# Swapping which engine makes two weight remainders at the three poolings of a float32 diffusion backbone

## The chip, the cores and the metric

One core of one Trainium2 chip. The metric is the device time of one execution, in microseconds (us). A change is judged against the median of several executions of the kernel before.

## What the kernel computes

One step of a two-layer backbone over 1152 tokens of width 1024: 128 context tokens and 1024 latent tokens. Layer 0 mixes tokens by a bidirectional recurrence, layer 1 by pooling. After each mixer comes a SwiGLU feed-forward with hidden width 2816. Cut to what matters here:

```python
def pool_mixer(h, pool_w, pool_b, pool_scale):      # windows 2, 4, 8, 16; four groups of 256 channels
    pooled = stack([centred_window_mean(groups[gi], win) - groups[gi] for gi, win in enumerate(POOL_WINDOWS)])
    y = einsum('btgc,gcd->btgd', pooled, pool_w)     # four 256 x 256 matrices
    return (y + pool_b) * pool_scale

def swiglu(h, w_in, w_out):
    gate, up = split(h @ w_in, 2)
    return (silu(gate) * up) @ w_out

x = x + g1 * rms_norm(mixer(h), post_g)              # then the same around swiglu
```

## The kernel before

**High and low parts.** Matmuls run in a rounded float32 format (`fp32r`). To keep precision every operand is split into a rounded high part and a low part (the remainder), and each product is three matmuls: high by high, low moving by high weight, high moving by low weight (`product`, L1042). Activations lie with channels on the partitions and tokens along the free dimension, in three groups of 384 tokens (0, 1, 2; in the last steps of layer 0 they are 392, 384 and 376).

**Weights.** They come in granules of 1 MiB (128 x 2048 floats). The SP queue loads them in a fixed order into two buffers `raw[q % 2]` (`load`, L980). A load may only start when the granule two places ahead of it in the order has been used up, that is when its low part is made: it waits for `ready(w)`, a count on `w_lo_pool` or on `w_lo_dve`, whichever engine makes that low part. ScalarE makes the high part by a copy (`split_hi`, L1488) into one of three slots `w % 3`, for which it waits until TensorE has finished with the granule three before. The low part, `raw - w_hi`, is made by GpSimd in one instruction (`split_lo`, L2665), or by VectorE in one (L2210) or in two halves of 1024 columns (`split_lo_half`, L2217). `ON_POOL` and `ON_DVE` list which granule is whose, `HALVES` after which of VectorE's additions the halves come, `AFTER_POOL` the granules whose low part VectorE makes whole behind a pooling step's additions.

**Steps.** The feed-forward runs in steps. A step has a block of 256 hidden channels (granules gate, up and down) and one to three token groups. For each group TensorE makes two gate and two up products, each 24 matmuls, then for each group eight down products (m = 0 to 7) of six matmuls. VectorE adds each down product to `y` (`ffn_add`, L2485), which frees its PSUM bank. In a step's first group the eight products use banks 4, 5, 0, 1, 4, 5, 4, 5. So product 4 waits for addition 0, product 5 for addition 1, product 6 for addition 4 and product 7 for addition 5. In a later group they alternate between banks 4 and 5. In layer 1, where a group has nothing to add to yet (`FRESH`), ScalarE copies the product to `y` instead (`copy_fresh`, L1808).

**The poolings.** Layers overlap: while TensorE does feed-forward steps of one group, the other engines do norms, windows and splits of another. In three steps (`POOL_AFTER`) TensorE makes, right after the down products, the eight pooling products of a group (`pool_out`), six matmuls each, into banks 4, 5, 2, 3, 4, 5, 2, 3. Product 0 waits for bank 4, product 1 for bank 5 and so for the last down product to be taken out. The first pooling is that of group 0, after a layer 0 step with group 2 alone. The second is that of group 1, after layer 1's step 1 with group 0 alone. The third is that of group 2, after layer 1's step 6 with groups 0 and 1, where group 1's down products are fresh and so taken out by ScalarE.

In these steps the load order is: down of the step, pooling weights, gate, up and down of the next step. The pooling weights and the next up share one raw buffer, the two downs and the next gate the other. `next_granules` gives the three granules [pooling, gate, up] whose splits are made there. ScalarE makes the high parts of pooling and gate one after the other behind the last hidden split, and the high part of up later. In the third pooling that comes, in ScalarE's order, between the copies of group 1's down products 6 and 7.

**Order.** Every engine's order is fixed while the program is built, by a planner (`feed_forward_work`, `planned`): each piece gets a due time `t + something` with an assumed cost, and chain work (norms, windows, pre-norm splits) is fitted between. On the chip engines then wait for semaphores only. Before, the pooling low part is made by VectorE in halves after down additions 3 and 4 of the step's last group, and the gate's by GpSimd, planned at t + 9.0. On top GpSimd waits there for the pooling low part (`pool.wait_ge(*ready(WEIGHT["pool", ...]))` in its `ffn_step`).

Of the kernel before, what the change touches and what calls it, by code (L numbers as in the profile page):

```python
# [104 lines left out]
POOL_AFTER = {(0, SNAKE + 11): 0, (1, 1): 1, (1, 6): 2}  # L105
# [12 lines left out]
def own(layer, s):  # L118

    return own(layer, s - 1) if s and STEPS[layer][s - 1][0] == STEPS[layer][s][0] else s  # L120
# [34 lines left out]
WEIGHT = {item: w for w, item in enumerate(i for i in STREAM if i[0] != "mod")}  # L155
# [229 lines left out]
def places(t):  # L385

    return [t + k / KT * AT_PRODUCT["gate"] for k in PLACES]
# [6 lines left out]
def next_granules(layer, s):  # L394

    if last_own(layer, s) != s:
        return []
    later = [WEIGHT[i] for i in STREAM[Q["down", layer, own(layer, s)] + 1:] if i[0] != "mod"]
    return later[:3 if (layer, s) in POOL_AFTER else 2]


SPLIT_HI, SPLIT_LO, SMALL, TAKE, FOLD = 2.0, 4.6, 0.3, 1.2, 1.0
# [7 lines left out]
def feed_forward_work():  # L410


    work, hooks = [], []
    for i, n in enumerate(W_OUTS):
        hooks += places(AT_WOUT[i])
        work.append(("ACT", ("take", n), AT["out", n], TAKE))
    for w, t in J1_SPLITS.items():
        low = ("DVE", 2.2) if w in DVE_SPLITS else ("POOL", SPLIT_LO)
        work += [("ACT", ("split", w), t, SPLIT_HI), (low[0], ("split", w), t + SPLIT_HI, low[1])]
    for g, t in ((1, MIXED_T[0]), (2, MIXED_T[1])):  # L420
        for part, (t0, t1) in enumerate(MIXED_PARTS):
            work += [("ACT", ("mixed", g, part), t + part * 1e-3, 0.45 * (t1 - t0)),
                     ("DVE", ("mixed", g, part), t + 0.5 + part * 1e-3, 0.5 * (t1 - t0))]
    for layer in range(2):
        for s in range(len(STEPS[layer])):
            groups = STEPS[layer][s][1]
            t = AT["gate", PAIR[layer, s, groups[0], 0]] - AT_PRODUCT["gate"]
            if own(layer, s) == s:
                w = WEIGHT["down", layer, s]
                t += DOWN_LATER if (layer, s) == (0, 0) else 0.0  # L430
                low = ("DVE", 2.2) if w in LAST_SPLITS else ("POOL", SPLIT_LO)
                work += [("ACT", ("split", w), t, SPLIT_HI), (low[0], ("split", w), t + SPLIT_HI, low[1])]
            if (layer, s) == (0, 1):
                work.append(("DVE", ("mod", -1), AT["gate", PAIR[layer, s, groups[0], 0]] + 0.4, MOD_SUM))
            for g in groups:
                for j in range(HB):
                    k = PAIR[layer, s, g, j]
                    t = AT["up", k]
                    for at in (AT["gate", k] - AT_PRODUCT["gate"], AT["gate", k]):
                        hooks += places(at) if at < FIRST_END or at >= LAST_BEGIN else [at]  # L440
                    one = FIRST_DVE if not FIRST_END <= t < LAST_BEGIN else OP["DVE"]
                    work += [("ACT", ("silu", k), AT["gate", k], OP["ACT"]), ("DVE", ("mul", k), t, one),
                             ("ACT", ("hi", k), t + 0.8, OP["ACT"]), ("DVE", ("lo", k), t + 1.6, one)]
                    if k in SUM_AFTER_PAIR:
                        work.append(("DVE", ("mod", k), t + 2.4, MOD_SUM))
                    if k in (COEFS_AFTER, LAST_COEFS_AFTER):
                        work.append(("DVE", ("coefs", k), t + 2.4, COEFS))
            for w in next_granules(layer, s):
                i = next_granules(layer, s).index(w)
                at = LATE_UP if w in AFTER_POOL else 1.5 + SPLIT_HI * i  # L450
                work.append(("ACT", ("split", w), t + at, SPLIT_HI))
                if w in HALVES:
                    for half, (g, m) in enumerate(HALVES[w]):
                        work.append(("DVE", ("split", w, half), AT["out", OUT[layer, s, g, m]] + 0.75, 1.1))
                elif w in AFTER_POOL:
                    work.append(("DVE", ("split", w), t + at + SPLIT_HI, 2.2))
                else:
                    before = [v for v in next_granules(layer, s)[:i] if v in ON_POOL]
                    at = 9.0 if (layer, s) in POOL_AFTER else 1.5 + SPLIT_HI + SPLIT_LO * len(before)
                    work.append(("POOL", ("split", w), t + at, SPLIT_LO))  # L460
            outs = [(n, True) for g in groups for n in range(OUT[layer, s, g, 0], OUT[layer, s, g, KT - 1] + 1)]
            if (layer, s) in POOL_AFTER:
                outs += [(OUT["pool", POOL_AFTER[layer, s], m], False) for m in range(KT)]
            for i, (n, added) in enumerate(outs):
                if not 0 < i < 4 or AT["out", n] >= LAST_BEGIN:
                    hooks.append(AT["out", n] - AT_PRODUCT["out"])
                if n in FRESH:
                    work.append(("ACT", ("add", n), AT["out", n], OP["ACT"]))
                elif added:
                    work.append(("DVE", ("add", n), AT["out", n], FIRST_DVE if not FIRST_END <= AT["out", n] < LAST_BEGIN else OP["DVE"]))  # L470
    return work, hooks


def planned():

    work, hooks = feed_forward_work()
    due, busy = {}, {"DVE": [], "ACT": [], "POOL": []}
    for engine, what, t, cost in sorted(work, key=lambda x: x[2]):  # L480
# [191 lines left out]
def halves():  # L672


    places, late = {}, []
    for layer in range(2):
        for s, (b, groups) in enumerate(STEPS[layer]):
            later = next_granules(layer, s)
            if (layer, s) in POOL_AFTER:
                places[later[0]] = [(groups[-1], 3), (groups[-1], 4)]  # L680
                late.append(later[2])
            elif later and later[0] in LAST_SPLITS:
                for w, g in zip(later, groups):
                    places[w] = [(g, 3), (g, 5)]
            elif later and len(groups) == 1 and (layer, s) != (0, 0):
                places[later[1]] = [(groups[-1], 5), (groups[-1], 7)]
    return places, late


HALVES, AFTER_POOL = halves()  # L690
DVE_SPLITS = [*[WEIGHT["w_out", i] for i in range(2, 6)], WEIGHT["gate", 0, 0], WEIGHT["up", 0, 0]]
ON_DVE = sorted([0, 4, 5, 6, 7, 8, 9, *DVE_SPLITS, *HALVES, *AFTER_POOL, LAST_SPLITS[-1]])
# [3 lines left out]
def program(nc, a, scratch_x, scratch_h, consts, outs):  # L696
    ctx = ExitStack()
    at = [(nc.sbuf_base + 31) // 32 * 32]
# [72 lines left out]
    with ctx:  # L771
# [110 lines left out]
        def ready(w):  # L882

            return (w_lo_dve, ON_DVE.index(w) + 1) if w in ON_DVE else (w_lo_pool, ON_POOL.index(w) + 1)
# [1767 lines left out]
        def _(pool):  # L2652
# [7 lines left out]
            def split_lo(w):  # L2660

                item = next(x for x, n in WEIGHT.items() if n == w)
                q = Q[item]
                pool.wait_ge(w_hi_ready, w + 1)
                pool.tensor_tensor(w_lo[:, slot(w), :], raw[:, q % 2, :], w_hi[:, slot(w), :].bitcast(F32),  # L2665
                                   ALU.subtract).then_inc(w_lo_pool, 1)
# [32 lines left out]
            z, s, s2, t = lam[:, 1, :], lam[:, 3, :], lam[:, 4, :], lam[:, 5, :]  # L2699
# [35 lines left out]
            def ffn_step(layer, s, upto):  # L2735
                for w in ([WEIGHT["down", layer, s]] if own(layer, s) == s else []) + next_granules(layer, s):
                    if w in ON_POOL:
                        upto(DUE["POOL", "split", w])
                        if (layer, s) in POOL_AFTER and w != WEIGHT["down", layer, s]:
                            pool.wait_ge(*ready(WEIGHT["pool", POOL_AFTER[layer, s]]))  # L2740
                        split_lo(w)

            def first_norms(g):
# [21 lines left out]
            for layer in range(2):  # L2765
                for s in range(len(STEPS[layer])):
                    ffn_step(layer, s, upto)
# [117 lines left out]
```

## Time and profile before

| | us |
|---|---|
| median of 3 executions | 2267.19 |
| lowest and highest | 2266.12, 2271.28 |
| the profiled execution, its own time | 2266.86 |
| its span, first to last instruction | 2265.1 |
| mean granted TensorE clock over the span | 0.997 of full |
| TensorE busy | 2231.6 |
| VectorE, ScalarE, GpSimd busy | 1374.7, 884.2, 713.9 |

The profiled execution takes 1.76 us outside its span, and is 0.33 us under the median. In the views that follow, times count from the start of the span. A row of a timeline has start, duration, engine, line, operation, written tile and read tiles, shape and count. In square brackets stands how long the engine had been idle before it and what ended that. PE is TensorE, DVE VectorE, ACT ScalarE, POOL GpSimd, SPq the queue that issues the weight loads.

### The profile page before, as it was taken

To read this page: it belongs to the slowest core of one execution; us is meant where nothing else is said; L and a number is where in the kernel's file an instruction comes from. 1 tells how busy PE (TensorE), PEld (TensorE's weight loads), DVE (VectorE), ACT (ScalarE), POOL (GpSimd) and SP (SyncE) were. 2 spreads that over 40 slices of the span, in tenths; PEclk is the share of its full clock that TensorE was granted. 3 is DMA by queue.
4 is the path that set the end of the run, shared out by engine and by line. 5 is a ranking of instruction groups with operands and counts; after the bars stand their busy time and mean duration, and the time that the engine had idled before them with its cause. 6 is when DMAs were issued, how large, how long until landed. Compare 5 with 4: busy or idle time off the path is not lost.

```text
span 2265.1 us, 31519 instructions
## 1 busy us (share of the span) xinstructions
PE 2231.6 (99%) x12816; PEld 2174.0 (96%) x12816; DVE 1374.7 (61%) x2288; ACT 884.2 (39%) x1226; POOL 713.9 (32%) x310
## 2 busy tenths in 40 slices
PE   8999999999999999999999999999999999999998
PEld 4988899999999999999999998999999999999998
DVE  6589855768757656533476687888365244443246
ACT  4587863344111111232353545654443323111134
POOL 3500021542121021332553545542353334121232
PEclk9999999999999999999999999999999999999999
DMA  9323233341433233433343454352343143321323
GB/s 306 120 76 106 96 129 138 127 152 63 134 109 125 94 98 112 132 129 103 112 140 122 150 171 136 130 198 80 124 155 131 56 135 126 112 75 56 102 94 121
DMA packets 211697, 276.12 MB, mean 122 GB/s; under 512 B 4776, under 2 KB 194784, under 8 KB 211040
## 3 DMA queue, kind: packets, MB, share of 16 engines
q1 hardware_dynamic: 183056, 224.36, 30.1%
q10 hardware_dynamic: 26768, 40.30, 5.1%
q0 software_dynamic: 1728, 9.44, 1.0%
q8 instruction: 101, 1.65, 0.3%
q14 instruction: 44, 0.36, 0.0%
HBM read 245.76 MB, written 28.32 MB: 121 GB/s over the span
## 4 chain that ended last, share of the span: by engine, by line
PE 85%; DVE 6%; issue 3%; ACT 2%; POOL 2%; DMA 1%; SPq 0%; ACTq 0%; POOLq 0%; DVEq 0%
PE bank L1042 82%; PE bank L1072 1%; DVE y L2142 1%; PE bank L1097 1%; POOL acc L2682 1%; POOL w_lo L2665 1%; ACT w_hi L1488 1%; DMA mod_stage<-in_l_mod_w 0%; DMA raw<-in_l_ffn_w_out 0%; DVE hid_lo L2465 0%; DVE pool_sum L2551 0%; DVE w_lo L2217 0%; PE bank L1117 0%; DVE y L2127 0%; DVE y L2485 0%
## 5 line engine op out<-in xcount | busy, mean ns | idle before, releaser
L1042 PE MATMUL bank<-mv_hi,w_hi 128*128 128x384 f32 (+2 forms) x2736 | 925.4, 338 | 7.6 <-ACT y L1808 4.1
L1042 PE MATMUL bank<-mv_lo,w_hi 128*128 128x384 f32 (+2 forms) x2736 | 918.4, 336 | 0.0
L1042 PE MATMUL bank<-mv_hi,w_lo 128*128 128x384 f32 (+2 forms) x2736 | 918.2, 336 | 0.0
L2665 POOL TENSOR_TENSOR w_lo<-raw,w_hi 128x2048 fp32r<-128x2048 f32 x106 | 491.4, 4641 | 1167.3 <-ACT w_hi L1488 1099.6
L1042 PEld LDWEIGHTS bank<-mv_hi,w_hi 128*128 128x128 f32 x2736 | 515.2, 188 | 14.0 <-issue 8.7
L1042 PEld LDWEIGHTS bank<-mv_lo,w_hi 128*128 128x128 f32 x2736 | 515.3, 188 | 0.8
L1042 PEld LDWEIGHTS bank<-mv_hi,w_lo 128*128 128x128 f32 x2736 | 515.1, 188 | 0.0
L1488 ACT ACTIVATE w_hi<-raw 128x2048 fp32r<-128x2048 f32 x159 | 299.6, 1908 | 393.1 <-DMA raw<-in_l_ffn_w_out 219.5
L1042 PE MATMUL bank<-hid_hi,w_hi 128*128 128x384 f32 (+2 forms) x1056 | 361.5, 342 | 6.4 <-DVE hid_lo L2465 3.1
L2485 DVE TENSOR_TENSOR y<-y,bank 128x384 f32<-128x384 f32 (+2 forms) x480 | 258.6, 553 | 160.3 <-PE bank L1042 160.3
L1042 PE MATMUL bank<-hid_hi,w_lo 128*128 128x384 f32 (+2 forms) x1056 | 355.7, 337 | 0.0
L1042 PE MATMUL bank<-hid_lo,w_hi 128*128 128x384 f32 (+2 forms) x1056 | 355.5, 337 | 0.0
L2462 DVE TENSOR_TENSOR hid<-hid,bank 128x384 f32<-128x384 f32 (+2 forms) x132 | 72.9, 552 | 446.6 <-PE bank L1042 446.4
L1800 ACT ACTIVATE hid_hi<-hid 128x384 fp32r<-128x384 f32 (+2 forms) x132 | 69.3, 525 | 413.9 <-DVE hid L2462 413.4
L1042 PEld LDWEIGHTS bank<-hid_hi,w_hi 128*128 128x128 f32 x1056 | 198.4, 188 | 14.2 <-DVE hid_lo L2465 5.2
L1042 PEld LDWEIGHTS bank<-hid_lo,w_hi 128*128 128x128 f32 x1056 | 198.5, 188 | 1.1
L1042 PEld LDWEIGHTS bank<-hid_hi,w_lo 128*128 128x128 f32 x1056 | 198.4, 188 | 0.0
L2039 DVE SCALAR_TENSOR_TENSOR mod_sum_norms<-raw,cond,mod_sum_norms 128x256 f32<-128x256 f32 x420 | 168.8, 479 | 0.0
L1793 ACT ACTIVATE hid<-bank 128x384 f32<-128x384 f32 (+2 forms) x132 | 64.4, 488 | 247.8 <-PE bank L1042 247.3
L2682 POOL TENSOR_TENSOR acc<-acc,wide 128x384 f32<-128x384 f32 (+2 forms) x124 | 138.3, 1115 | 20.8 <-ACT wide L1498 13.1
L2465 DVE TENSOR_TENSOR hid_lo<-hid,hid_hi 128x384 fp32r<-128x384 f32 (+2 forms) x132 | 102.3, 775 | 68.7 <-ACT hid_hi L1800 68.3
L2217 DVE TENSOR_TENSOR w_lo<-raw,w_hi 128x1024 fp32r<-128x1024 f32 x72 | 109.0, 1515 | 3.0 <-ACT w_hi L1488 2.8
(163 smaller groups left out, 1831.5 us busy)
## 6 DMA issues: line engine op xcount, KB each, us to landing
raw<-in_l_ffn_w_in SPq DMA_DIRECT2D x92, 1024.0 KB, 5.1
raw<-in_l_ffn_w_out SPq DMA_DIRECT2D x46, 1024.0 KB, 4.9
raw<-in_l_mod_w SPq DMA_DIRECT2D x42, 1024.0 KB, 5.1
residual<-y ACTq DMA_DIRECT2D x10, 1536.0 KB, 6.9
x_old<-residual ACTq DMA_DIRECT2D x10, 1536.0 KB, 7.0
raw<-in_l_w_in SPq DMA_DIRECT2D x8, 1024.0 KB, 5.5
mod_stage<-in_l_mod_w SPq DMA_DIRECT2D x6, 1024.0 KB, 12.3
raw<-in_l_w_out SPq DMA_DIRECT2D x6, 1024.0 KB, 5.4
```

The source lines that it names most:

```text
L1042: last = pe.matmul(out, w, x, start=start and n == 0, stop=stop and n == len(steps) - 1)
L1072: last = pe.matmul(out, cond[:, k, :], src[:, k * 2 * P:(k + 1) * 2 * P], start=k == 0, stop=k == KT - 1)
L1488: act.activation(w_hi[:, slot(w), :], raw[:, q % 2, :], ACT.Copy).then_inc(w_hi_ready, 1)
L1793: act.activation(h, bank[2 * (k % 2)][:, 0:t1 - t0], ACT.Silu).then_inc(silu_done, 1)
L1800: act.activation(hid_hi[:, j, t0:t1], h, ACT.Copy).then_inc(hid_hi_done, 1)
L2039: ins = dve.scalar_tensor_tensor(out=dst, in0=src_k, scalar=cond[:, k, c:c + 1], in1=dst, op0=ALU.mult, op1=ALU.add)
L2217: ins = dve.tensor_tensor(w_lo[:, slot(w), v], raw[:, q % 2, v], w_hi[:, slot(w), v].bitcast(F32), ALU.subtract)
L2462: dve.tensor_tensor(h, h, bank[2 * (k % 2) + 1][:, 0:t1 - t0], ALU.mult).then_inc(hid_ready, 1)
L2465: dve.tensor_tensor(hid_lo[:, j, t0:t1], h, hid_hi[:, j, t0:t1].bitcast(F32), ALU.subtract).then_inc(hid_split, 1)
L2485: dve.tensor_tensor(dst, dst, src, ALU.add).then_inc(out_taken, 1)
L2665: pool.tensor_tensor(w_lo[:, slot(w), :], raw[:, q % 2, :], w_hi[:, slot(w), :].bitcast(F32), ALU.subtract).then_inc(w_lo_pool, 1)
L2682: ins = pool.tensor_tensor(out, tiles[:, tile[0]] if m == 1 else out, tiles[:, tile[1]], ALU.add)
```

## The change

At the three poolings the low part of the pooling weights is made by GpSimd in one instruction, planned at t + 1.5 + 2.0 = t + 3.5. The low part of the next gate granule is made by VectorE in two halves, at the places where it made the pooling one, after additions 3 and 4 of the step's last group. GpSimd's extra wait is gone. The due time that GpSimd had there (9.0) is gone with it. `ON_DVE`, `ON_POOL` and the counts that `ready` gives follow from `HALVES`. Loads, high parts and TensorE's order are as they were.

```diff
                 else:
                     before = [v for v in next_granules(layer, s)[:i] if v in ON_POOL]
-                    at = 9.0 if (layer, s) in POOL_AFTER else 1.5 + SPLIT_HI + SPLIT_LO * len(before)
+                    at = 1.5 + SPLIT_HI + SPLIT_LO * len(before)
                     work.append(("POOL", ("split", w), t + at, SPLIT_LO))
...
             if (layer, s) in POOL_AFTER:
-                places[later[0]] = [(groups[-1], 3), (groups[-1], 4)]
+                places[later[1]] = [(groups[-1], 3), (groups[-1], 4)]
                 late.append(later[2])
...
                     if w in ON_POOL:
                         upto(DUE["POOL", "split", w])
-                        if (layer, s) in POOL_AFTER and w != WEIGHT["down", layer, s]:
-                            pool.wait_ge(*ready(WEIGHT["pool", POOL_AFTER[layer, s]]))
                         split_lo(w)
```

## Rows read from the trace of the kernel before

**Rows 1.** The page: busy time of TensorE, and the chain that ended last, by engine.
```profile
PE 2231.6 (99%) x12816; PEld 2174.0 (96%) x12816; DVE 1374.7 (61%) x2288; ACT 884.2 (39%) x1226; POOL 713.9 (32%) x310
...
PE 85%; DVE 6%; issue 3%; ACT 2%; POOL 2%; DMA 1%; SPq 0%; ACTq 0%; POOLq 0%; DVEq 0%
```
**Rows 2.** Timeline of TensorE: its idle time at the poolings, and at 1383.
```profile
1264.23 0.44 PE L1042 MATMUL bank<-hid_hi,w_hi 128*128 128x376 f32 x1 [0.15 <-DVE y L2485]
1265.83 0.44 PE L1042 MATMUL bank<-hid_hi,w_hi 128*128 128x376 f32 x1 [0.29 <-DVE y L2485]
...
1383.17 0.45 PE L1042 MATMUL bank<-mv_hi,w_hi 128*128 128x384 f32 x1 [1.86 <-DVE mv_lo L2179]
...
1434.77 0.44 PE L1042 MATMUL bank<-hid_hi,w_hi 128*128 128x384 f32 x1 [0.17 <-DVE y L2485]
...
1436.37 0.44 PE L1042 MATMUL bank<-hid_hi,w_hi 128*128 128x384 f32 x1 [0.28 <-DVE y L2485]
...
1603.47 0.41 PE L1042 MATMUL bank<-mv_hi,w_hi 128*128 128x384 f32 x1 [4.07 <-ACT y L1808]
```
**Rows 3.** Timeline of ScalarE: the high parts of pooling and gate weights, each pooling.
```profile
1258.93 1.90 ACT L1488 ACTIVATE w_hi<-raw 128x2048 fp32r<-128x2048 f32 x1
1258.93 3.70 ACT L1488 ACTIVATE w_hi<-raw 128x2048 fp32r<-128x2048 f32 x2
1429.44 1.90 ACT L1488 ACTIVATE w_hi<-raw 128x2048 fp32r<-128x2048 f32 x1
1582.86 1.90 ACT L1488 ACTIVATE w_hi<-raw 128x2048 fp32r<-128x2048 f32 x1
```
**Rows 4.** Timeline of VectorE: low halves and additions at the first two poolings.
```profile
1262.51 1.22 DVE L2217 TENSOR_TENSOR w_lo<-raw,w_hi 128x1024 fp32r<-128x1024 f32 x1
1263.64 0.54 DVE L2485 TENSOR_TENSOR y<-y,bank 128x376 f32<-128x376 f32 x1
...
1434.17 0.55 DVE L2485 TENSOR_TENSOR y<-y,bank 128x384 f32<-128x384 f32 x1
...
1438.19 3.23 DVE L2607 TENSOR_TENSOR mv_lo<-wide,mv_hi 128x384 fp32r<-128x384 f32 x2
```
**Rows 5.** Timeline of GpSimd: the gate's low part at the first pooling.
```profile
1265.39 4.60 POOL L2665 TENSOR_TENSOR w_lo<-raw,w_hi 128x2048 fp32r<-128x2048 f32 x1 [16.02 <-DVE w_lo L2217]
```
**Rows 6.** Timelines of GpSimd and VectorE: a low half that meets a GpSimd low part.
```profile
1404.71 4.56 POOL L2665 TENSOR_TENSOR w_lo<-raw,w_hi 128x2048 fp32r<-128x2048 f32 x1 [6.92 <-ACT w_hi L1488]
1407.29 3.06 DVE L2217 TENSOR_TENSOR w_lo<-raw,w_hi 128x1024 fp32r<-128x1024 f32 x1 [2.60 <-ACT w_hi L1488]
```
**Rows 7.** All 72 low halves on VectorE: duration ns, lowest, median and highest.
```profile
L2217 DVE TENSOR_TENSOR w_lo<-raw,w_hi x72: 1209/1218/3062, 584.8 to 2219.6; 128x1024 fp32r<-128x1024 f32 x72
```
**Rows 8.** Third pooling: timelines of VectorE, SP, ScalarE and TensorE.
```profile
1593.48 2.35 DVE L2217 TENSOR_TENSOR w_lo<-raw,w_hi 128x1024 fp32r<-128x1024 f32 x2
...
1595.86 0.37 SPq L980 DMA_DIRECT2D raw<-in_l_ffn_w_in  x1
...
1597.34 0.49 ACT L1808 ACTIVATE y<-bank 128x384 f32<-128x384 f32 x1 [0.55 <-PE bank L1042]
1601.04 1.91 ACT L1488 ACTIVATE w_hi<-raw 128x2048 fp32r<-128x2048 f32 x1 [3.21 <-DMA raw<-in_l_ffn_w_in]
...
1598.00 0.34 PE L1042 MATMUL bank<-hid_hi,w_lo 128*128 128x384 f32 x1
```
**Rows 9.** Stretches of 4 us: busy by engine (x instructions), granted clock, DMA share, GB/s.
```profile
1384.00:1388.00 4.00, 4.00 (x23) 3.69 (x23) 2.89 (x7) 3.49 (x6) 1.43 (x1) 1.00 0.56 194
1604.00:1608.00 4.00, 4.00 (x16) 4.00 (x15) 1.74 (x2) 2.47 (x5) 1.00 (x1) 0.58 0.54 189
1608.00:1612.00 4.00, 4.00 (x24) 4.00 (x24) 0.00 (x0) 2.06 (x4) 2.03 (x2) 1.00 0.43 148
```
**Rows 10.** Timeline of TensorE: first slow matmul after that stall, and first fast one.
```profile
1604.59 0.49 PE L1042 MATMUL bank<-mv_hi,w_hi 128*128 128x384 f32 x1
...
1608.06 0.34 PE L1042 MATMUL bank<-mv_hi,w_lo 128*128 128x384 f32 x1
```

## The prediction

> **What bounds the kernel now.** I began with the page. TensorE is busy for 2231.6 of 2265.1 us, and 85% of the chain that ended last is TensorE's own [rows 1]. So the change can only take away idle time of TensorE, add some, or alter its clock. I then went through TensorE's timeline for rows with an idle time in brackets, around the three steps that are touched [rows 2]. The first pooling has idle times of 0.15 and 0.29 us, ahead of down products 6 and 7, and both end on an addition of VectorE. The second has 0.17 and 0.28 us at the same places. The third has one of 4.07 us, ended by ScalarE's copy of a down product. From 1436.37 to that one, and from it to the last steps, no other stands in the timeline, so what TensorE loses or gains there is carried to the end.
>
> The cause of the 4.07 us is read from the other engines [rows 8]. VectorE makes the pooling low halves only at 1593.48 to 1595.83, since in a two-group step they stand behind the second group's additions. Only then may SP load the next up into that buffer, at 1595.86. ScalarE starts its high part at 1601.04, 5.2 us later, having waited 3.21 us for the load. Behind it in ScalarE's order is the copy of down product 7, which frees the bank of pooling product 1. TensorE stands until 1603.47. After that idle time the granted clock falls: 0.58 in the mean over 1604 to 1608, 16 matmuls against 24 in the next 4 us [rows 9]. The slow matmuls go from 1604.59 to 1608.06 [rows 10], eleven of them at 0.32 us each, which is the lower level of 1.2 GHz for most of the stretch.
>
> **Third pooling, moved low part.** The pooling high part ends at 1582.86 + 1.90 = 1584.76 [rows 3]. GpSimd is free, since the piece that it makes there today waits for VectorE and starts after 1595.83, and nothing is queued ahead of the new one. With 4.60 us [rows 5] its low part ends at 1589.4. The up load then starts 6.4 us earlier and has landed by 1594.6, taking 5.2 us as before. ScalarE's next limit is TensorE: the slot is free when down product 7 is done. Its last matmul starts at 1598.00 and lasts 0.34 us, so the high part can start at 1598.4 [rows 8]. That is 2.64 us earlier than 1601.04, and copy and TensorE follow it in the same order. **Term: -2.64**, leaving 1.43 us of idle time. The order on ScalarE is kept, so the copy is still behind 1.91 us of high part and the stall doesn't vanish. VectorE's halves stay at 1593.48, now for the gate, which is needed only after the eight pooling products, so they cost nothing. On SP the next down is queued behind the up load. Its buffer comes free at 1595.83 instead of when GpSimd's gate part ends. It arrives earlier, and no engine waits for it sooner, because its slot is held by the pooling weights.
>
> The clock: with an idle time of 1.86 us at 1383.17 [rows 2] the next 4 us ran at granted 1.00 with 23 matmuls, 0.174 us each [rows 9]. I take the remaining 1.43 us, which is shorter, as harmless. The fall cost 3.47 - 11 x 0.174 = 1.56 us. **Term: -1.56.**
>
> **First and second pooling, moved low part.** Here the step has one group, and the halves come early. The pooling high part ends at 1258.93 + 1.90 = 1260.83 [rows 3], GpSimd starts within 0.1 us of it, at 1260.9, and with 4.60 us ends at 1265.5. VectorE reaches its first half at 1262.51 [rows 4], in the middle of that. The gate's high part, second of ScalarE's pair, ends at 1262.63 [rows 3], which by itself would cost 0.1 us. The larger matter is what two such instructions do to each other. Before, they never met at these places, because GpSimd waited for VectorE. They met elsewhere: at 1407.29 a half started under a GpSimd low part of 1404.71 to 1409.27. It took 3.06 instead of 1.22 us and ended 1.08 us after GpSimd's [rows 6, 4]. It did nothing until GpSimd was through, and then ran in its usual time. In the timelines 29 of the 72 halves start under a GpSimd low part, and each ends 1.07 to 1.09 us after it; this one, the longest, stands for them (the median half takes 1218 ns) [rows 7]. By the Trainium skill (SBUF — State Buffer, Who interferes with whom) a VectorE instruction with two SBUF inputs and a GpSimd one that reads SBUF exclude each other for the whole instruction; the trace agrees with 3.06 us. By the same section additions with one input in PSUM stay free.
>
> So the first half ends at 1265.5 + 1.08 = 1266.58. Addition 4 began 0.09 us before the end of its half (1263.64 against 1263.73), so it begins at 1266.49, 2.85 us late. Down product 6 needs its bank and starts at 1267.08 for 1264.23. The second half runs alone, so product 7 keeps its 0.29 us of idle time and is late by the same 2.85. In the second pooling the sum is 1429.44 + 1.90 + 0.07 + 4.60 + 1.08 - 0.09 = 1437.00 against 1434.17 [rows 3, 4]: 2.83 us. **Terms: +2.85 and +2.83.** The bounds: 0.1 us each if the two ran side by side, 4.60 each if the wait cost a whole GpSimd low part. I take the middle values because [rows 6] show exactly this pair.
>
> Each leaves an idle time of 3.0 us (0.15 + 2.85). Whether the clock falls after it, no row shows: it fell after 4.07 and not after 1.86. The price lies between 0 and 1.56 us for each. 3.0 is about as far from one as from the other, so I take one fall of the two. **Term: +1.56.**
>
> What GpSimd gives up later is worth nothing to TensorE. At the second pooling two window low parts on VectorE now take 3.23 us [rows 4], as GpSimd's gate part holds them up. They get some 2 us back, but there is no idle time of TensorE from 1436.37 to the third pooling that this could shorten. Pooling weights are ready at 1265.5 and 1436.0, before the additions that TensorE waits for anyway. The up load is released when GpSimd ends, 0.1 to 0.2 us later than before, and has many us of slack. The dropped wait costs nothing. The planner's order of other pieces on GpSimd I take as unchanged.
>
> **Sum.** +2.85 + 2.83 + 1.56 - 2.64 - 1.56 = +3.04 us. On the profiled execution (2266.86) that is 2269.9. On the median, 0.33 above it, it is **2270.2**. About 0.2%, 4.5 us, is what a measurement of this kernel can tell from no change, so I forecast a small loss that reads as no change.
>
> **Rivals.** (1) **The new stalls go to the slow side.** The mechanism is the same lock, at down product 6 of the first two poolings, but the clock falls after both stalls: +4.60, so 2271.8, just over the bound. It decides once both 3.0 us gaps are followed by slow matmuls. If the third gain fails too, because the up load lands after 1598.4 + 2.64 (it would have to take over 11.6 us in place of 5.2) or the copy stays behind something else, the sum is 5.68 + 1.56 = +7.2, so 2274.4. For it: the 3.0 us are long beside 1.86. Against the second part: [rows 8] name the load as what was waited for.
> (2) **The clock never falls in the first two.** The sum is +1.48, so 2268.7. For it: work follows each gap after which only 0.29 is idle.
> (3) **No mutual blocking.** Then 0.1 + 0.1 - 4.20 = -4.0, so 2263.2, which is the gain that the edit could bring at most. It speaks against it that [rows 6] show the blocking on the same two instructions. It would hold only if GpSimd started so late that VectorE's halves were through. But its input is ready 1.7 us before the halves begin.
> (4) **The change does nothing**, if the moved low part were ready no sooner, for example behind norm sums on GpSimd: 2267.2. At the third pooling GpSimd is idle.
>
> **How the numbers follow.** One fall of the clock 0.40; both falls 0.21; no fall 0.16; the third gain missing 0.09; blocking absent or much smaller 0.06; nothing 0.03; knock-on stalls larger than the sum 0.05. The most likely gives 2270.2. The range runs from 2266.0, under the case without a fall (2268.7) and with allowance for the spread of executions (2266.12 to 2271.28 before), to 2274.5, which takes in rival 1 with its worse half. Out of it are mainly rival 3 and larger knock-ons. Over 2271.7 counts as slower: half of the case with both falls, nearly all of the missing gain and the knock-ons, and some spread of the likeliest, 0.28. Under 2262.7 is faster: a part of rival 3 and spread, 0.03. The rest is 0.69.
>
> **What would show it.** At the first two poolings a GpSimd low part that starts right after the first of ScalarE's pair, a first half on VectorE of some 4 us (1262.6 to 1266.6), idle time of about 3.0 us before down product 6 and 0.3 before product 7. At the third, GpSimd's part at 1584.8 in the old times (all later by some 6 us), the up load 6.4 us earlier against its surroundings, ScalarE's high part waiting for TensorE in place of the load, and 1.4 us idle before pooling product 1 with a granted clock of 1.00 after it. It is wrong if a half under GpSimd's part takes 1.22 us, if the 4.07 stays, or if the additions behind the halves hold nothing up.

## The result and the profile after

| | before | after |
|---|---|---|
| median, us (22 executions each) | 2267.52 | 2270.85 |
| lowest and highest | 2261.94, 2271.28 | 2266.48, 2273.20 |
| profiled execution, its own time and span | 2266.86, 2265.1 | 2269.52, 2267.7 |
| mean granted TensorE clock | 0.997 | 0.997 |

The ratio is 1.0013, with a 95% interval from 1.0007 to 1.0019. The medians differ by 3.3 us, and the loss lies between 1.6 and 4.3 us: small, but clear of zero. The forecast was 3.0 us of loss. One execution of the first experiment below (4466.8 us) and one of the second (3312.2 us) took far longer than all others and are left out of every figure.

The page after, the lines of [rows 1]:

```profile
PE 2232.3 (98%) x12816; PEld 2175.5 (96%) x12816; DVE 1379.4 (61%) x2288; ACT 884.0 (39%) x1226; POOL 713.5 (31%) x310
...
PE 86%; DVE 5%; issue 3%; ACT 2%; POOL 2%; DMA 1%; SPq 0%; ACTq 0%; POOLq 0%; DVEq 0%
```

The page shows next to nothing of the change. TensorE's timeline does, at the places of [rows 2]:

```profile
1264.87 0.44 PE L1042 MATMUL bank<-hid_hi,w_hi 128*128 128x376 f32 x1 [3.00 <-DVE y L2485]
...
1384.64 0.45 PE L1042 MATMUL bank<-mv_hi,w_hi 128*128 128x384 f32 x1 [1.86 <-DVE mv_lo L2179]
...
1439.75 0.69 PE L1042 MATMUL bank<-hid_hi,w_hi 128*128 128x384 f32 x1 [3.00 <-DVE y L2485]
...
1607.72 0.41 PE L1042 MATMUL bank<-mv_hi,w_hi 128*128 128x384 f32 x1 [1.48 <-ACT y L1808]
```

Two idle times of 0.15 and 0.17 us have become 3.00 us each. The waits of 0.29 and 0.28 us behind them have no row any more. The 4.07 us at the third pooling have become 1.48. The idle time at these places sums to 4.96 before and 7.48 after, a loss of 2.52 us.

The first pooling after, in the timelines of GpSimd and VectorE (compare [rows 4 to 6]):

```profile
1258.69 4.59 POOL L2665 TENSOR_TENSOR w_lo<-raw,w_hi 128x2048 fp32r<-128x2048 f32 x1 [11.53 <-ACT w_hi L1488]
...
1260.44 3.92 DVE L2217 TENSOR_TENSOR w_lo<-raw,w_hi 128x1024 fp32r<-128x1024 f32 x1
1264.28 0.53 DVE L2485 TENSOR_TENSOR y<-y,bank 128x376 f32<-128x376 f32 x1
1264.74 1.21 DVE L2217 TENSOR_TENSOR w_lo<-raw,w_hi 128x1024 fp32r<-128x1024 f32 x1
```

GpSimd's low part ends at 1263.28, and VectorE's half at 1264.36, 1.08 us later, as [rows 6] had shown elsewhere. Addition 4 begins at 1264.28, as the half ends, and TensorE goes on 0.59 us after that. The second half, with GpSimd through, takes 1.21 us.

The third pooling after, in the timelines of GpSimd, SP and ScalarE (compare [rows 8]):

```profile
1591.68 4.65 POOL L2665 TENSOR_TENSOR w_lo<-raw,w_hi 128x2048 fp32r<-128x2048 f32 x1 [25.54 <-ACT w_hi L1488]
...
1596.36 0.37 SPq L980 DMA_DIRECT2D raw<-in_l_ffn_w_in  x1
...
1605.28 1.91 ACT L1488 ACTIVATE w_hi<-raw 128x2048 fp32r<-128x2048 f32 x1 [0.61 <-PE bank L1042]
1607.10 0.47 ACT L1808 ACTIVATE y<-bank 128x384 f32<-128x384 f32 x1
```

The up load goes out when GpSimd's part ends. ScalarE's high part waits for TensorE and no longer for the load. The copy that TensorE needs is still behind its 1.91 us.

A fall of the clock, in what follows, is a stretch of a few microseconds in which the granted clock is at its lower level of 1.2 GHz (0.50 of full). The clock after each idle time, in stretches of the profile after (the granted clock is the third value from the end):

```profile
1264.00:1268.00 4.00, 3.13 (x11) 2.81 (x12) 2.95 (x5) 0.00 (x0) 0.00 (x0) 0.68 0.88 292
...
1384.60:1388.60 4.00, 3.96 (x14) 3.96 (x15) 3.77 (x9) 2.28 (x3) 0.23 (x1) 0.57 0.76 261
1439.70:1443.70 4.00, 3.95 (x14) 3.95 (x15) 2.25 (x4) 0.00 (x0) 0.00 (x0) 0.59 1.05 364
1607.60:1611.60 4.00, 3.88 (x22) 3.91 (x23) 2.39 (x2) 3.50 (x7) 0.99 (x1) 1.00 0.21 51
```

It fell after both new idle times, and not after the 1.48 us at the third pooling. It also fell at 1384, after the same 1.86 us that [rows 9] show without a fall.

TensorE makes the same 12816 matmuls in the same order in both kernels. So the cost of each pooling, idle time and slow matmuls together, can be read from the starts of the same matmuls ahead of it and behind it:

| matmul | starts before | starts after | difference |
|---|---|---|---|
| first pooling, the last ahead of down product 6 | 1263.75 | 1261.53 | -2.22 |
| the 41st behind that one | 1271.82 | 1273.54 | +1.72 |
| second pooling, the last ahead of down product 6 | 1434.27 | 1436.42 | +2.15 |
| the 41st behind that one | 1442.40 | 1448.28 | +5.88 |
| third pooling, the last ahead of pooling product 1 | 1599.06 | 1605.90 | +6.84 |
| the 41st behind that one | 1612.07 | 1614.73 | +2.66 |

The first two poolings cost 3.94 and 3.73 us, and the third gains 4.18: a loss of 3.49 us, beside the 3.3 between the medians. The two spans differ by 2.6 us and not by 3.5 because of things outside the poolings. The profile before has two falls of the clock, near 457 and 501, that the one after lacks, and so the matmuls after start 2.22 us earlier at the first pooling. Between the first and second pooling 0.43 us is lost again, a stretch that holds the fall at 1384. Between the second and third 0.96 us is lost, where the profile after has an idle time of 0.72 us at 1520.98, ended by a norm sum of GpSimd. This one comes and goes: the second profile of the change has 0.51 us there, and the one with the first two poolings alone has none. Its cause stays open.

### The profile page after: what moved, and what is told of

It reads as the page before. It is cut to its first block, busy times and chain, and to the rows that moved or that the text cites. A ratio compares the mean times of both kernels' runs of the same rounds, so it can differ in the third digit from the quotient of the medians.

```text
span 2267.7 us, 31516 instructions
## 1 busy us (share of the span) xinstructions
PE 2232.3 (98%) x12816; PEld 2175.5 (96%) x12816; DVE 1379.4 (61%) x2288; ACT 884.0 (39%) x1226; POOL 713.5 (31%) x310
## 4 chain that ended last, share of the span: by engine, by line
PE 86%; DVE 5%; issue 3%; ACT 2%; POOL 2%; DMA 1%; SPq 0%; ACTq 0%; POOLq 0%; DVEq 0%
PE bank L1042 82%; POOL acc L2682 1%; PE bank L1072 1%; PE bank L1097 1%; ACT w_hi L1488 1%; POOL w_lo L2665 1%; DVE y L2142 1%; DMA raw<-in_l_ffn_w_out 1%; PE bank L1117 0%; DVE hid_lo L2465 0%; PE bank L1128 0%; PE bank L1402 0%; DVE wide L2150 0%; DMA x_stage<-in_x_sample 0%; DVE y L2127 0%
## 5 line engine op out<-in xcount | busy, mean ns | idle before, releaser
L2217 DVE TENSOR_TENSOR w_lo<-raw,w_hi 128x1024 fp32r<-128x1024 f32 x72 | 114.4, 1589 | 3.4 <-ACT w_hi L1488 3.1
```

What stands on the lines that cost most here:

```text
L2217: ins = dve.tensor_tensor(w_lo[:, slot(w), v], raw[:, q % 2, v], w_hi[:, slot(w), v].bitcast(F32), ALU.subtract)
```

## The experiments

In the diffs `KEPT` lists the poolings that stay as before.

**The change at the third pooling alone** (`KEPT = ((0, SNAKE + 11), (1, 1))`), and **at the first two alone** (`KEPT = ((1, 6),)`):

```diff
-                    at = 9.0 if (layer, s) in POOL_AFTER else 1.5 + SPLIT_HI + SPLIT_LO * len(before)
+                    at = 9.0 if (layer, s) in KEPT else 1.5 + SPLIT_HI + SPLIT_LO * len(before)
...
-                places[later[0]] = [(groups[-1], 3), (groups[-1], 4)]
+                places[later[0 if (layer, s) in KEPT else 1]] = [(groups[-1], 3), (groups[-1], 4)]
...
-                        if (layer, s) in POOL_AFTER and w != WEIGHT["down", layer, s]:
+                        if (layer, s) in KEPT and w != WEIGHT["down", layer, s]:
```

> The change made at the third pooling alone; the first two as before. Theory A (mutual blocking of GpSimd's and VectorE's two-input instructions at the first two poolings, earlier up load at the third): down products 6 and 7 of the first two poolings wait 0.15 to 0.3 us as before, the third pooling waits 1.4 to 1.5 us, and the time is 4.1 us under before (2.6 less idle, 1.5 for the clock that no longer falls there), about 2263.4. Theory B (the third pooling gained nothing, the whole change cost 3.3 us evenly): about 1 us over before.

> The change made at the first two poolings alone; the third as before. Theory A: 3.0 us idle before down product 6 in both, 4.0 us idle at the third, and the time 5.7 us over before, plus 1.5 us for each of the two new idle times after which the clock falls: 5.7 to 8.8, most likely 7.2, so about 2274.7. Theory B: some 2 us over before.

The third alone: 2263.4 us against 2267.85, ratio 0.9982 (0.9973 to 0.9991), so 4.4 us faster (2.0 to 6.1). The first two alone: 2275.38, ratio 1.0038 (1.0025 to 1.0051), 7.5 us slower by the medians, and between 5.7 and 11.6 by the interval. Theory A had 4.1 under and 7.2 over. Theory B, an even cost with nothing gained, is out. The parts add up to 3.1 us of loss, beside the 3.3 of the whole. Read by the same matmuls as above, the three poolings cost 0.0, 0.0 and -4.2 us with the third alone, and 3.8, 3.7 and -0.1 us with the first two alone: each part does in its own place what it did in the whole. TensorE's timeline with the third alone, down product 6 of the first two poolings and pooling product 1 of the third:

```profile
1267.92 0.44 PE L1043 MATMUL bank<-hid_hi,w_hi 128*128 128x376 f32 x1 [0.15 <-DVE y L2486]
...
1439.04 0.44 PE L1043 MATMUL bank<-hid_hi,w_hi 128*128 128x384 f32 x1 [0.17 <-DVE y L2486]
...
1605.41 0.41 PE L1043 MATMUL bank<-mv_hi,w_hi 128*128 128x384 f32 x1 [1.47 <-ACT y L1809]
```

and with the first two alone:

```profile
1267.15 0.44 PE L1043 MATMUL bank<-hid_hi,w_hi 128*128 128x376 f32 x1 [2.98 <-DVE y L2486]
...
1441.86 0.69 PE L1043 MATMUL bank<-hid_hi,w_hi 128*128 128x384 f32 x1 [2.99 <-DVE y L2486]
...
1611.32 0.41 PE L1043 MATMUL bank<-mv_hi,w_hi 128*128 128x384 f32 x1 [4.01 <-ACT y L1809]
```

**The halves behind GpSimd's part.** The whole change, with VectorE's two halves at the first two poolings moved behind additions 6 and 7. The planner's times stay:

```diff
-                        if (g, m) in HALVES.get(w, []):
-                            half = HALVES[w].index((g, m))
+                        late = {6: 3, 7: 4}.get(m) if (layer, s) in ((0, SNAKE + 11), (1, 1)) else m
+                        if (g, late) in HALVES.get(w, []):
+                            half = HALVES[w].index((g, late))
```

> The whole change, but at the first two poolings VectorE makes the gate's halves behind additions 6 and 7 in place of 3 and 4, so behind the end of GpSimd's low part. Theory A: the halves take 1.22 us each, no 3.0 us idle time is left at the first two poolings (at most some 0.2 us at a pooling product), the third waits 1.4 to 1.5 us, and the time is 4 to 5 us under before, about 2263. Theory C (the delay of the first two poolings comes from GpSimd's or ScalarE's new timing and not from where VectorE's half stands): the idle time stays near 3 us and the time is that of the change, 2270.9.

2261.83 us against 2267.85, ratio 0.9975 (0.9967 to 0.9984): 6.0 us faster than before, somewhat more than expected. By the same matmuls the poolings give 5.2 of it (0.5, 0.5 and 4.2). The first pooling, timelines of GpSimd, VectorE and TensorE:

```profile
1262.13 4.63 POOL L2666 TENSOR_TENSOR w_lo<-raw,w_hi 128x2048 fp32r<-128x2048 f32 x1 [11.54 <-ACT w_hi L1488]
...
1266.84 1.22 DVE L2217 TENSOR_TENSOR w_lo<-raw,w_hi 128x1024 fp32r<-128x1024 f32 x1
...
1268.43 1.22 DVE L2217 TENSOR_TENSOR w_lo<-raw,w_hi 128x1024 fp32r<-128x1024 f32 x1
...
1268.66 0.41 PE L1042 MATMUL bank<-mv_hi,w_hi 128*128 128x384 f32 x1 [0.24 <-DVE y L2485]
```

GpSimd works as early as in the change, yet no half is held up, and 0.24 us of idle time is left (0.22 in the second pooling). So it isn't GpSimd's or ScalarE's timing that cost the 3.0 us (theory C), but the half that stood ahead of an addition while GpSimd ran.

**GpSimd's part in two instructions.** The whole change, with the pooling low part in two instructions of 1024 columns:

```diff
+                if item[0] == "pool":
+                    h = GC // 2
+                    link(pool.tensor_tensor(w_lo[:, slot(w), 0:h], raw[:, q % 2, 0:h], w_hi[:, slot(w), 0:h].bitcast(F32),
+                                            ALU.subtract))
+                    pool.tensor_tensor(w_lo[:, slot(w), h:GC], raw[:, q % 2, h:GC], w_hi[:, slot(w), h:GC].bitcast(F32),
+                                       ALU.subtract).then_inc(w_lo_pool, 1)
+                    return
```

> The whole change, but GpSimd makes the pooling low part in two instructions of 1024 columns, the second issued when the first is done. If the blocking lasts for one whole instruction of the other engine and no longer (theory A), VectorE's first half gets in when GpSimd's first ends (about 2.3 us after it began, 0.6 to 0.8 us after VectorE was ready): it ends about 1.9 us after it came up in place of 3.9, the idle time before down product 6 falls from 3.0 to about 1.0 us, and product 7 may wait for GpSimd's second part. If GpSimd keeps its way in until its whole work is done (theory D), the first half takes 3.9 us as in the change. The time is 1 to 2 us under the change by A, the same by D.

2270.98 us, ratio 1.0011 (1.0002 to 1.0020), the time of the change. Timelines of GpSimd, VectorE and TensorE at the first pooling:

```profile
1258.87 2.42 POOL L2667 TENSOR_TENSOR w_lo<-raw,w_hi 128x1024 fp32r<-128x1024 f32 x1 [11.54 <-ACT w_hi L1488]
1261.37 3.23 POOL L2669 TENSOR_TENSOR w_lo<-raw,w_hi 128x1024 fp32r<-128x1024 f32 x1
...
1260.62 1.75 DVE L2217 TENSOR_TENSOR w_lo<-raw,w_hi 128x1024 fp32r<-128x1024 f32 x1
...
1262.75 2.93 DVE L2217 TENSOR_TENSOR w_lo<-raw,w_hi 128x1024 fp32r<-128x1024 f32 x1
...
1262.88 0.44 PE L1042 MATMUL bank<-hid_hi,w_hi 128*128 128x376 f32 x1 [0.84 <-DVE y L2485]
...
1266.19 0.68 PE L1042 MATMUL bank<-hid_hi,w_hi 128*128 128x376 f32 x1 [2.01 <-DVE y L2485]
```

By instruction theory A holds and D falls. VectorE's first half gets in between GpSimd's two. GpSimd's second then waits in turn, 3.23 us for a piece that took 2.42, and holds VectorE's second half for 2.93 us. The blocking goes both ways and lasts one instruction. The idle time is not what I had priced: I had counted the 0.84 us and only mentioned the 2.01. Together they are 2.85 us, where the change had 3.00 in one piece. The time doesn't decide between the theories. The interval of 0.5 to 4.5 us over before holds the time of the change and also the 1 to 2 us less that I expected. The profiled execution was the fastest of ten (2265.65 us): the clock didn't fall at its second pooling, which cost 2.4 us, while the first, with a fall, cost 3.7.

**The dropped wait alone.** The kernel before, the parts made where they were, without GpSimd's wait and its due time of 9.0. The three engines besides TensorE make the same tiles in the same order as before, so the due time by itself reordered nothing:

```diff
-                    at = 9.0 if (layer, s) in POOL_AFTER else 1.5 + SPLIT_HI + SPLIT_LO * len(before)
+                    at = 1.5 + SPLIT_HI + SPLIT_LO * len(before)
...
-                        if (layer, s) in POOL_AFTER and w != WEIGHT["down", layer, s]:
-                            pool.wait_ge(*ready(WEIGHT["pool", POOL_AFTER[layer, s]]))
```

> The kernel before with only GpSimd's wait for the pooling low part dropped and its due time changed; the pooling halves stay on VectorE, the gate's low part on GpSimd. Theory A: GpSimd starts right behind the gate's high part, at about the start of VectorE's first half. Whichever is first holds the other: the first half takes 1.2 us or waits 4.6 us, GpSimd's runs after or before it, and one of the two halves takes some 4 to 5 us. So 3 to 4.5 us idle before down product 6 or 7 at the first two poolings and 4.0 us at the third as before; time 6 to 11 us over before. If the dropped wait cost nothing by itself (theory C), the time is that of before.

2281.82 us against 2267.86, ratio 1.0061 (1.0047 to 1.0075): 14.0 us slower, over the range expected. Its timelines of GpSimd, VectorE and TensorE at the first pooling:

```profile
1263.24 5.40 POOL L2665 TENSOR_TENSOR w_lo<-raw,w_hi 128x2048 fp32r<-128x2048 f32 x1 [13.33 <-ACT w_hi L1488]
...
1263.04 1.22 DVE L2217 TENSOR_TENSOR w_lo<-raw,w_hi 128x1024 fp32r<-128x1024 f32 x1
...
1264.63 5.10 DVE L2217 TENSOR_TENSOR w_lo<-raw,w_hi 128x1024 fp32r<-128x1024 f32 x1
...
1270.24 0.44 PE L1042 MATMUL bank<-hid_hi,w_hi 128*128 128x376 f32 x1 [4.17 <-DVE y L2485]
```

VectorE's first half is there first and takes its 1.22 us, and GpSimd's part, which starts 0.20 us after it, stretches to 5.40. The second half meets it and takes 5.10 us. TensorE stands for 4.17 us ahead of down product 7 (4.16 in the second pooling).

The third pooling had 4.75 us of idle time for 4.07. Here GpSimd's part (1600.26 to 1604.88) met a window sum of VectorE ahead of the halves. Timelines of VectorE with the wait dropped, and in the kernel before:

```profile
1604.14 2.37 DVE L2551 TENSOR_TENSOR pool_sum<-pool_sum 128x397 f32<-128x397 f32 x3
...
1590.53 1.77 DVE L2551 TENSOR_TENSOR pool_sum<-pool_sum 128x397 f32<-128x397 f32 x3
```

The three instructions together took 0.60 us longer. The pooling halves, and the up load that waits for them, came that much later.

Two idle times grew by 3.9 us each, one by 0.7, which makes 8.4 us. The clock fell after all three. In the second and third pooling it was at its lower level for all of the next 4 us:

```profile
1270.20:1274.20 4.00, 3.96 (x14) 3.96 (x15) 2.68 (x5) 0.26 (x1) 0.00 (x0) 0.59 0.86 283
1447.00:1451.00 4.00, 3.94 (x12) 3.94 (x13) 2.09 (x6) 0.00 (x0) 0.00 (x0) 0.50 0.84 271
1617.70:1621.70 4.00, 3.94 (x12) 3.97 (x13) 2.33 (x2) 2.39 (x5) 0.07 (x1) 0.50 0.20 57
```

By the same matmuls the three poolings cost 5.45, 6.06 and 1.30 us, 12.8 of the 14.0; the rest is within the interval (10.7 to 17.0). So the wait in the kernel before was no mere order: it kept the two engines apart.

**The copy ahead of the high part.** The kernel before, with ScalarE's up high part at the third pooling behind the copy of down product 7:

```diff
-                at = LATE_UP if w in AFTER_POOL else 1.5 + SPLIT_HI * i
+                at = (17.5 if (layer, s) == (1, 6) else LATE_UP) if w in AFTER_POOL else 1.5 + SPLIT_HI * i
```

> The kernel before, but at the third pooling ScalarE copies down product 7 out ahead of the up high part (due 17.5 for 16.0). If the third pooling's idle time is only the order on ScalarE behind a late load (theory A), the 4.07 us there are gone although the load is as late as before; something later may wait up to 1 us, as the last window's high part still stands behind the up high part. Time 4 to 5.6 us under before. If the load itself is needed by TensorE (theory B), some 3 us of idle time stay ahead of the next gate or up product.

2263.35 us against 2267.86, ratio 0.9978 (0.9969 to 0.9988), 4.5 us faster without any low part moved. Timelines of ScalarE and TensorE:

```profile
1598.54 0.49 ACT L1808 ACTIVATE y<-bank 128x384 f32<-128x384 f32 x1 [0.55 <-PE bank L1042]
1601.19 1.92 ACT L1488 ACTIVATE w_hi<-raw 128x2048 fp32r<-128x2048 f32 x1 [2.16 <-DMA raw<-in_l_ffn_w_in]
...
1604.22 0.41 PE L1042 MATMUL bank<-mv_hi,w_hi 128*128 128x384 f32 x1 [1.53 <-ACT y L1911]
```

The load is as late as before, but TensorE waits 1.53 us, for a pooling product's own copy, which now stands behind the high part. That is more than the 1 us that I had allowed. What cost 4.07 us was a copy queued behind a load, not the need for the loaded weights.

**Both repairs together**, the halves behind additions 6 and 7 and the copy first:

> The version with the halves behind additions 6 and 7 and, at the third pooling, the copy of down product 7 ahead of the up high part. Theory A: 0.25 us idle at the first two poolings, and the 1.48 us of the third gone too; time 7 to 8 us under before, about 2260.3, which is some 1.5 us under the version without the second edit.

2260.37 us, ratio 0.9972 (0.9961 to 0.9982): 7.5 us faster than before and some 10 faster than the change. The third pooling has no idle time left in TensorE's timeline. Of its own the second edit brought 1.5 us between the two medians, which were taken in different sets. The intervals overlap, so that step alone isn't shown by time, only by the missing 1.48 us.

**The change once more, for the clock:**

> The change once more, for the clock: idle times of 3.0, 3.0 and 1.5 us at the same places. If the clock falls after a 3.0 us idle time every time (theory E), two falls there as in the first profile; if it depends on chance (theory F), one or none in some executions. The 1.86 us idle time at 1384 was followed by a fall in the change's profile and by none in the profile before, so by F it may differ here too.

It took 2272.46 us, with idle times of 3.02, 2.99 and 1.47 us. Its stretches behind each, and behind the 1.87 us at 1388.25:

```profile
1268.50:1272.50 4.00, 4.00 (x14) 4.00 (x15) 2.16 (x4) 0.00 (x0) 0.00 (x0) 0.57 1.03 358
1388.30:1392.30 4.00, 4.00 (x22) 3.69 (x22) 3.67 (x9) 2.40 (x3) 0.34 (x1) 1.00 0.78 260
1443.00:1447.00 4.00, 4.00 (x15) 4.00 (x16) 2.31 (x4) 0.00 (x0) 0.00 (x0) 0.62 1.06 365
1610.60:1614.60 4.00, 3.95 (x23) 3.98 (x24) 2.33 (x2) 3.50 (x7) 1.01 (x1) 1.00 0.20 51
```

Over the ten profiles of this study the clock fell after each of the six idle times of 3.0 us (this one, the change's and the first two alone). At 1384 it fell after seven of the ten of 1.86 to 1.90 us. At the third pooling it never fell after the five of 1.47 or 1.48. Of the two of 2.0 us in the kernel with GpSimd's part in two, one was followed by a fall and one not. Theory E holds for 3.0 us in all six cases, theory F for about 2.

The length of an idle time alone doesn't decide it. Elsewhere in the program shorter ones are followed by a fall. In the kernel before, a timeline of TensorE and a stretch:

```profile
501.09 0.83 PE L1128 MATMUL bank<-ones,acc 128*128 128x1 f32 x6 [1.19 <-POOL acc L2682]
...
501.00:506.00 5.00, 4.91 (x21) 4.91 (x22) 0.34 (x2) 0.29 (x1) 2.00 (x3) 0.66 0.60 204
```

After 1.2 us of idle time and six matmuls of a single column the clock fell here in eight of the ten profiles. After 1.62 us at 1408 it fell in none. What decides it, no run here settles.

## Why the prediction was right

**The mutual blocking** was sized from one row and held to a tenth: the half ended 1.08 us after GpSimd's, idle time 3.00 us against 3.0 foretold. The late halves, GpSimd's part in two and the dropped wait each show it in another order of arrival. Here the Trainium skill (SBUF — State Buffer, Who interferes with whom) agrees in more than the one direction that the trace before bore out: whichever starts first holds the other for its whole instruction (5.10 us for VectorE in one order, 5.40 for GpSimd in the other).

**One detail was missed.** I let product 7 keep its 0.29 us. It vanished in both poolings. In the first, product 7 starts 2.85 us later against the matmul ahead of the stall, just as I had summed, but product 6 runs into the slow stretch and takes up the 0.29 us of waiting. So each new stall adds 2.56 and 2.55 us of idle time, and not 2.85.

**The third pooling** went as worked out: the load released by GpSimd, ScalarE waiting for TensorE, 1.48 us left against 1.43. With the fall of the clock gone, the change there alone measured 4.4 us under before, and 4.2 by the same matmuls, against 4.20 in the sum.

**The falls of the clock** were the step that missed, in their number and in their price. I took one fall for the two new stalls, at 1.56 us, and the profiles show two every time, as rival 1 had it. But rival 1, at 2271.8, was priced too high as well. The first two poolings cost 3.94 and 3.73 us, which is 1.09 and 0.90 over the 2.85 and 2.83 of waiting that I had summed. So the two falls together added 1.99 us and not 3.12. Part of the difference is the 0.29 us of waiting that the slow matmuls took up; the rest isn't explained. The poolings sum to 3.94 + 3.73 - 4.18 = 3.49 us against my 3.04. One fall too few and a price too high nearly cancelled: that the sum came so near was in this part luck. I also took 1.86 us as harmless on the strength of one profile; in most profiles it is not.

**The dropped wait** costs nothing once the roles are swapped, as I said, but for a reason that I hadn't given. In the kernel before it kept GpSimd away from VectorE's halves, as its removal alone shows with 14.0 us. The swap brings the collision back on the other side, for 7.5 us. The change nearly breaks even only because the third pooling, where VectorE's halves come late, gains 4.4.

## What to carry to other kernels

When work moves to an idle engine, look at what the other one does in that very stretch. In this kernel GpSimd's low parts and VectorE's instructions with two SBUF inputs ran one after the other: 31 of the 72 halves of the change start under a GpSimd low part, and each ends 1.08 or 1.09 us after it. So a short piece ahead of an addition that TensorE waits for must not stand under a long one of GpSimd. Look behind a long wait for what is queued there in order: a copy that frees a bank belongs ahead of a high part that waits for a load. Count idle time of TensorE with the slow matmuls that may follow it: at these poolings 0.8 to 1.1 us on top of the delay for stalls of 3.0 us, and 1.6 for the one of 4.07. To see what a change costs in one place, compare the starts of the same matmul ahead of it and behind it in both profiles.

## What was not expected of the hardware

A 1.86 us idle time at the same place of the same program is followed by a fall of the granted clock in one execution and not in the next (0.57 and 1.00 over 4 us in the two profiles of the change). Such falls go along with the spread of executions: of the 22 of the change, the two at a mean clock of 0.998 took 2267.2 us on average, the five at 0.995 took 2272.4.
